# State-space tables moved from GpSimd to VectorE, V copies to ScalarE, and four modulation panels behind the key norm, in a hybrid MLA and S5 layer on eight cores

## The chip, the cores and the metric

The kernel runs on all eight cores of one Trainium2 chip. Every core computes 64 of the 512 latent tokens (66 rows with a neighbour on each side for the convolution) and repeats what all tokens share. The metric is the device time of the slowest core in microseconds. The engines are TensorE (PE), VectorE (DVE), ScalarE (ACT), GpSimd (POOL) and SyncE (SP), which issues nearly all loads.

## The reference

One layer, cut to what matters:

```python
mod = silu(c) @ w_mod + b_mod                 # six vectors of 1024: sh1 sc1 g1 sh2 sc2 g2 (ctx: from c_ctx)
h  = rmsnorm(x)  * (1 + sc1) + sh1            # 512 latent tokens; ctx: 256, with csh1, csc1
cq, ckv, kr, u, gl = split(h @ w_in)          # 384, 256, 32, 512, 2048 columns
q  = rope(rmsnorm(rmsnorm(cq) @ w_uq))        # 8 heads of 64+32
k, v = split(rmsnorm(ckv) @ w_ukv);  k = rope(rmsnorm([k, kr]))
a  = softmax(q k^T) v @ w_o                   # keys: latent and context tokens
xs = scan(lam_bar * state + b_bar * u)        # S5: 32 groups, 64 complex states, both directions
s  = glu(gelu(C xs + d_skip * u) @ w_glu)
x  = x + g1 * ((sigmoid(ga) * a + sigmoid(gs) * s) @ w_out)
x  = x + g2 * conv_ffn(rmsnorm(x) * (1 + sc2) + sh2)   # w_up, 3-tap conv, silu gate, w_down
```

All is float32.

## The kernel before, in words

**Panels.** The weights are 84 panels of 1 MB or less, loaded by SP in the order of STREAM: `mod1` (first third of w_mod, products on PE), `ckv`, `kr`, `mod2` (16 panels of w_mod, multiplied and summed on DVE, one instruction per half panel, line 1192), `u`, `cq`, `ukv`, `uq`, `gate`, `wo`, `glu`, `wout`, `up`, `down`. A ring of six slots of 8 KB per partition holds them up to `cq`; then five, then three (0 to 2), since tables come to lie in the others. `positions()` gives each panel the slot that GIVEN_BACK says is free first, and SP issues the load only when the slot's last panel is `used`. From N_LATE on, panels take late slots (LATE), each free once a semaphore has its count.

**S5 by chunks of 8 tokens.** 96 chunks of context and latent tokens, 32 groups in four blocks b. Each block needs tables of powers of lambda: E (rotations per chunk, `e_table(h)`: EE[0] for blocks 0 and 1, EE[1] for 2 and 3; 7 levels of 6 instructions, doubling the chunks), BP (B with the turns, 12 instructions of 512 elements) and CP (C with the turns, 12 of 576). POOL also prepares zp (the factors of E), BB (the scaled B), rotates q, and makes diagonals for the gates.

**Order.** Each engine's order is the order of its code, with semaphores between them. Load phase: DVE makes the powers of lambda and the norm's factors, PE turns x and multiplies mod1, DVE and ACT make xnT with the gains. PE: latent (`kvw`) products, u products, cq, twelve tiles of ukv, uq, five gate panels, the turned q (`q_T`), then per head the turned keys (`k_T`), with three gate panels between heads. DVE: 16 mod2 panels, then BP1, the root for cq, then per ukv tile the copy of V, a reduction and one part of CP1; the root of q (`qst_ready`), the key norm (`k_ready`), copies of qT and of half of each head's kT. POOL: BP0, E0, BP2, CP0, rotation of q, E1, CP2, CP3, BP3. Then attention per head (scores, row maximum on DVE, exp on ACT, turned probabilities, product with V).

**State-space part.** Per block PE turns u (`turn_u`) and BP (`turn_bp`), makes the chunk kernels from CP (`kernels_of_chunks`), the products (`products_of_u`), and the outputs of the block before (`outputs`). DVE: four products with E (W, tmpA, tmpB), chunk kernels Kf, two sums, two scans, eight short products, four SBD (`state_ready`). ACT copies u, the windows and the `decays`. SP sends Kf to a scratch and back as TTm. Then wo, glu, merge, wout, 22 up panels, 11 down.

## Time and profile before

| | |
|---|---|
| median of 3 runs | 452.95 us (452.12 to 454.46) |
| profiled execution | 453.24 us, span of its slowest core 451.4 us |
| cores | 447.0 to 451.4 us, granted clock 0.947 to 0.958 |
| busy | PE 366.6, DVE 291.9, POOL 221.6, ACT 163.7 us |
| DMA | 97.34 MB, mean 216 GB/s |

The span is cut into stages by what PE does: load phase to 53 us, latent and u products to 122, cq, ukv, uq and gates to 194, turned keys to 212, attention to 234, state-space part to 310, then the panels of wo to down to the end. Busy time alone doesn't say what sets the end: in each stage one looks for the engine that the others wait for. Times of rows are from the span's start.

### The profile page before, as it was taken

Reading aid. Unit: us, or ns where it says so; the run is one execution under the profiler, and the core shown is the slowest. Engines: PE = TensorE matmul, PEld = TensorE weight load, DVE = VectorE, ACT = ScalarE, POOL = GpSimd, SP = SyncE. Lnnn points to the kernel's source line nnn. Section 1 sums busy time; section 2 is a strip of 40 time slices with the busy share of each in tenths; the row PEclk is TensorE's granted clock in tenths of the full one; section 3 lists DMA queues with packets and bytes.
Section 4 is the critical chain, followed back from the end, with each engine's and each line's share of the span. In section 5 each row is a group of like instructions: output and inputs, shape, how many; then the busy total and the mean of one; then the engine's idle time right before and its main releaser. Section 6 shows DMA issues by size and latency. Waiting matters only on the chain.

```text
span 451.4 us, 6761 instructions; the slowest of 8 cores (447.0 to 451.4 us)
## 1 busy us (share of the span) xinstructions
PE 366.6 (81%) x2487; PEld 243.0 (54%) x2487; DVE 291.9 (65%) x644; ACT 163.7 (36%) x365; POOL 221.6 (49%) x258
## 2 busy tenths in 40 slices
PE   0148799999882499989986729869997999999995
PEld 0036577544350145656575628835365878888731
DVE  6740463998899999942675985996325466666511
ACT  2565401410120133123566435312233475566310
POOL 1193099999999997999989970101000000000000
PEclk9999889999997599989999958989999899999999
DMA  7999969999994006631900321589999999999400
GB/s 207 320 347 279 327 139 327 323 321 317 289 289 163 1 0 229 213 118 24 280 25 1 71 46 26 148 215 336 338 346 343 341 340 333 319 337 343 178 1 23
DMA packets 22979, 97.34 MB, mean 216 GB/s; under 512 B 3584, under 2 KB 9568, under 8 KB 12962
## 3 DMA queue, kind: packets, MB, share of 16 engines
q1 hardware_dynamic: 22002, 95.20, 66.2%
q10 hardware_dynamic: 944, 1.70, 1.0%
q8 instruction: 20, 0.33, 0.3%
q14 instruction: 13, 0.11, 0.1%
HBM read 94.57 MB, written 2.33 MB: 215 GB/s over the span
## 4 chain that ended last, share of the span: by engine, by line
PE 41%; DVE 10%; issue 4%; ACT 2%; DVEq 0%; ACTq 0%
PE ps L1551 26%; PE ps L1937 4%; PE ps L1727 2%; DVE W L1431 2%; PE ps L1918 2%; DVE W L1086 2%; PE ps L1777 2%; DVE SBD L1086 1%; PE ps L1716 1%; DVE tmpB L1086 1%; DVE tmpA L1086 1%; PE ps L1863 1%; PE ps L1736 1%; PE ps L1836 1%; PE ps L1822 1%
## 5 line engine op out<-in xcount | busy, mean ns | idle before, releaser
L1192 DVE SCALAR_TENSOR_TENSOR ring<-ring,c_row 128x1024 f32<-128x1024 f32 x32 | 49.6, 1569 | 14.4 <-DMA ring<-in_panels 13.8
L1094 DVE SCALAR_TENSOR_TENSOR cv<-ps,VEC,cv 128x64 f32<-128x64 f32 x88 | 23.0, 282 | 32.2 <-ACT cv L1057 30.6
L1551 PE MATMUL ps<-ring,h2T 128*67 128x256 f32 x176 | 41.9, 381 | 0.3 <-DVE ring_lo L482 0.3
L1551 PE MATMUL ps<-ring,xnT 128*128 128x512 f32 x96 | 41.5, 592 | 0.0
L1551 PE MATMUL ps<-ring,hoT 128*66 128x256 f32 (+1 forms) x160 | 35.5, 381 | 2.5 <-DMA ring<-in_panels 2.5
L1551 PE MATMUL ps<-ring,ckv 128*128 128x512 f32 x48 | 23.6, 650 | 16.0 <-DVE V L1090 15.2
L1551 PE MATMUL ps<-up_hi,h2T_hi 128*67 128x256 f32 x88 | 29.2, 332 | 2.9 <-DVE ring_lo L482 2.9
L1593 PE MATMUL ps<-ring,cs 128*32 128x256 f32 x128 | 10.3, 447 | 25.3 <-DMA ring<-in_panels 24.5
L1551 PEld LDWEIGHTS ps<-ring,hoT 128*66 128x66 f32 x160 | 22.7, 143 | 14.8 <-issue 4.0
L1551 PEld LDWEIGHTS ps<-ring,xnT 128*128 128x128 f32 x96 | 18.2, 190 | 22.1 <-issue 22.0
L1551 PEld LDWEIGHTS ps<-ring,h2T 128*67 128x67 f32 x176 | 23.0, 140 | 10.7 <-ACT Usb L1048 0.4
L638 POOL TENSOR_TENSOR pt<-E,zp 128x512 f32<-128x512 f32 (+5 forms) x28 | 28.2, 1006 | 0.0
L1645 PE MATMUL ps<-kvw,xnT 128*128 128x288 f32 x96 | 26.3, 440 | 1.6 <-DVE xnT L1091 1.6
L482 DVE TENSOR_TENSOR ring_lo<-ring,up_hi 128x1024 fp32r<-128x1024 f32 x22 | 26.6, 1218 | 0.0
L1551 PEld LDWEIGHTS ps<-ring,ckv 128*128 128x128 f32 x48 | 9.8, 210 | 28.6 <-DVE V L1090 17.0
L1551 PE MATMUL ps<-ring_lo,h2T_hi 128*67 128x256 f32 x88 | 25.1, 285 | 0.0
L1551 PE MATMUL ps<-up_hi,h2T_lo 128*67 128x256 f32 x88 | 25.1, 285 | 0.0
L763 POOL TENSOR_TENSOR gdiag<-ident,modb 128x1024 f32<-128x1024 f32 x2 | 3.8, 1902 | 42.0 <-PE ps L1863 25.0
L1645 PEld LDWEIGHTS ps<-kvw,xnT 128*128 128x128 f32 x96 | 19.9, 209 | 7.5 <-issue 1.6
L638 POOL TENSOR_TENSOR E<-E,zp 128x512 f32<-128x512 f32 (+5 forms) x28 | 22.5, 805 | 2.2
L1048 ACT ACTIVATE Usb<-ps,row_scale 67x256 f32<-67x256 f32 x22 | 10.3, 469 | 35.8 <-PE ps L1551 35.8
L476 ACT ACTIVATE up_hi<-ring 128x1024 fp32r<-128x1024 f32 x22 | 23.1, 1049 | 0.0
(272 smaller groups left out, 867.0 us busy)
## 6 DMA issues: line engine op xcount, KB each, us to landing
ring<-in_panels SPq DMA_DIRECT2D x78, 1024.0 KB, 17.3
xall<-in_x SPq DMA_DIRECT2D x1, 2048.0 KB, 14.7
TTm<-kf_scratch SPq DMA_DIRECT2D x32, 64.0 KB, 2.7
u_scratch<-ust ACTq DMA_DIRECT2D x6, 256.0 KB, 9.2
ring<-in_panels SPq DMA_DIRECT2D x2, 768.0 KB, 11.3
ustage<-u_scratch SPq DMA_DIRECT2D x8, 192.0 KB, 4.6
ring<-in_panels SPq DMA_DIRECT2D x2, 576.0 KB, 10.4
xall<-in_ctx SPq DMA_DIRECT2D x1, 1024.0 KB, 18.8
```

Source lines behind the costliest of these rows:

```text
L476: act.activation(up_hi[f % 4][:, :], ring[SLOT[n]][:, PW // 2:], ACT.Copy).then_inc(up_hi_ready, 1)
L482: dve.tensor_tensor(ring_lo[SLOT[n]][:, PW // 2:], ring[SLOT[n]][:, PW // 2:], up_hi[f % 4][:, :].bitcast(F32), ALU.subtract).then_inc(up_ ...
L638: ch(pool.tensor_tensor(o_, x_.to_broadcast(shape), y_.to_broadcast(shape), ALU.mult))
L1048: act.activation(Usb[f % 3][:, :], own_bank("up", f)[0:ROWS + 1, 0:256], ACT.Identity, scale=row_scale[:, 0:1]).then_inc(up_read, 1)
L1086: return V_.tensor_tensor(o_, x_, y_, op)
L1094: return V_.scalar_tensor_tensor(out=o_, in0=x_, scalar=s, in1=y_, op0=op0, op1=op1)
L1192: ins = V_.scalar_tensor_tensor(out=w[:, i, :] if last else vjunk[:, :], in0=w[:, i, :], scalar=1.0, in1=c_[:, :], op0=ALU.mult, op1=ALU.m ...
L1431: ch(V_.tensor_tensor_scan(w, decays, w, 0.0, ALU.mult, ALU.add))
L1551: ins = pe.matmul(out_, w_, x_, start=(first and i == 0), stop=(last and i == len(wx) - 1))
L1593: ins = pe.matmul(bank[6 + p % 2][g:g + 32, 0:256], cs[:, k, :], w[:, k, :], start=k < 4, stop=k >= 4)
L1645: ins = pe.matmul(bank[t][:, 0:KVL + ROPE], xnT[:, k, P * t:P * t + P], kvw[:, k, :], start=k == 0, stop=k == KD - 1)
L1937: ins = pe.matmul(bank[4][OWN * half:OWN * half + OWN, :], actT[:, k, :], w[:, kk, 512 * half:512 * half + 512], start=k == 0, stop=k == K ...
```

## The change

1. E0 is built by DVE (`e_level`) in the load phase, once POOL has zp (`zp_ready`), ahead of the gains. 2. BP0 and BP1 are built by DVE (`bp_half`), a half of one direction behind each of the mod2 panels 3 to 10. 3. BP2 by DVE behind the key norm, and then the last four mod2 panels (12 to 15) and gain2, ahead of the copies of qT and kT. 4. CP0 by DVE, two parts behind the kT copy of each of six heads. 5. V is copied by ACT in the ukv tiles. 6. All eight gate panels stand ahead of the turned q and keys on PE, and share ring slots 0 to 2 with the last four mod2 panels. 7. POOL keeps zp, BB, the rotation of q, E1, CP2, CP3, BP3; E1 starts at `k_ready`. 8. c (broadcast) and b are loaded behind mod1, the small tables later; wo moves from the ring to late slots, loaded within the state-space part. 9. CP3 and U1, PT1, Pm1, decay1 lie in ring slots 0 and 1; U2 has a place of its own and no longer waits for block 0's states, nor does decay1.

```diff
-STREAM = ["mod1"] * 6 + ["ckv", "kr"] + ["mod1"] * 2 + ["mod2"] * 2 + ["u"] * 2 + ["mod2"] * 14 + ["cq"] * 2 + ["ukv"] + ["uq"] * 2 \
-    + ["gate"] * 8 + ["wo"] * 2 + ["glu"] * 4 + ["wout"] * 4 + ["up"] * KF + ["down"] * (KF // 2)
+STREAM = ["mod1"] * 6 + ["ckv", "kr"] + ["mod1"] * 2 + ["mod2"] * 3 + ["u"] * 2 + ["mod2"] * 9 + ["cq"] * 2 + ["ukv"] + ["uq"] * 2 \
+    + ["gate"] * 5 + ["mod2", "gate"] * 3 + ["mod2"] + ["wo"] * 2 + ["glu"] * 4 + ["wout"] * 4 + ["up"] * KF + ["down"] * (KF // 2)
...
-N_CQ, N_MID, N_LATE = STREAM.index("cq") + 2, STREAM.index("gate") + 2, STREAM.index("glu")
-
-LATE = ((197.375, "v_mm", 2), (113, "y_mm", 2), (122, "u_group", 3 * NB), (130, "u_group", 3 * NB), (97, "v_mm", 3),
-        (181.25, "y_mm", 3), (168, "bp_T", 16), (138, "v_mm", 4), (189.375, "y_mm", 4), (105, "yown_ready", 2))
-LATE_RING = {1: ("y_mm", 4), 3: ("state_ready", 16), 4: ("state_ready", 16), 5: ("state_ready", 16)}
+N_CQ, N_MID, N_LATE = STREAM.index("cq") + 2, STREAM.index("gate") + 4, STREAM.index("wo")
+
+LATE = ((151.5, "v_mm", 1), (197.375, "v_mm", 2), (113, "y_mm", 2), (122, "u_group", 3 * NB), (130, "u_group", 3 * NB),
+        (97, "v_mm", 3), (181.25, "state_ready", 8), (168, "bp_T", 16), (138, "y_mm", 3), (189.375, "y_mm", 4), (105, "yown_ready", 2))
+LATE_RING = {0: ("y_mm", 4), 1: ("y_mm", 4), 2: ("v_mm", 4), 3: ("state_ready", 16), 4: ("state_ready", 16), 5: ("state_ready", 16)}
...
-LATE_TURN = list(LATE_SLOTS)[:8] + [0, 2, 3, 4, 5, 1] + list(LATE_SLOTS)[8:]
+LATE_TURN = list(LATE_SLOTS)[1:9] + [2, 3, 4, 5, 0, 1] + list(LATE_SLOTS)[9:]
...
-        if n >= STREAM.index("wo"):
+        if N_MID < n < N_LATE and stage == "mod2":
             slots.remove(1)
...
-        s = LATE_TURN[(n - N_LATE) % len(LATE_TURN)] if n >= N_LATE else min(slots, key=release)
+        s = LATE_SLOTS[0] if n == N_LATE else LATE_TURN[(n - N_LATE - 1) % len(LATE_TURN)] if n > N_LATE else min(slots, key=release)
...
-        BP_kb = (189.375, 197.375, 97, 138)
+        BP_kb = (189.375, 197.375, 97, 16)
...
-        U_ = [at(f"U{i}", kb, [P, GB, NK]) for i, kb in enumerate((147.125, 8, 180.25))]
+        U_ = [at(f"U{i}", kb, [P, GB, NK]) for i, kb in enumerate((147.125, 9, 142))]
-        decay_ = [at(f"decay{i}", kb, [P, 2, PB, NK]) for i, kb in enumerate((76.25, 177.25))]
+        decay_ = [at(f"decay{i}", kb, [P, 2, PB, NK]) for i, kb in enumerate((76.25, 12))]
...
-            sp.dma_start(c_row[:, :], a["c"].rearrange("(o n) -> o n", o=1).to_broadcast([P, D])).then_inc(c_in, 16)
...
+                if n == N_OF["mod2"][0]:
+                    sp.dma_start(c_row[:, :], a["c"].rearrange("(o n) -> o n", o=1).to_broadcast([P, D])).then_inc(c_in, 16)
+                if n == N_OF["uq"][0]:
+                if n == N_OF["gate"][0]:
...
-                if n == N_OF["wo"][0]:
-                    sp.wait_ge(k_T, 2 * H)
...
-                if b == 2:
-                    load(N_LATE)
-            for n in range(N_LATE + 1, len(STREAM)):
+                if b >= 1:
+                    load(N_LATE + b - 1)
+            for n in range(N_LATE + 3, len(STREAM)):
...
+            pool.tensor_copy(zp[:, :, :, 0:1], zp[:, :, :, 0:1]).then_inc(zp_ready, 1)
...
-            bp_table(0)
-
-            pool.wait_ge(mod1_T, MOD1_PE)
-            e_table(0)
-
-            pool.wait_ge(kv_done, LAT_TILES + U_TILES)
-            bp_table(2)
-
-            for i in range(3):
-                pool.wait_ge(u_out[i], 16 * (NT // 3))
-            cp_table(0)
-
...
+            pool.wait_ge(k_ready, 1)
-            pool.wait_ge(o_mm, H)
+            used(pool, last_of(0, N_LATE))
+            used(pool, last_of(1, N_LATE))
+            used(pool, last_of(2, N_LATE))
...
+                act.activation(V[t // 2][:, 256 * (t % 2):256 * (t % 2) + 256].rearrange("p (h e) -> p h e", h=4),
+                               bank[t % 4][:, :].rearrange("p (h e) -> p h e", h=4)[:, :, NOPE:], ACT.Identity,
+                               scale=rl[:, t // 2:t // 2 + 1]).then_inc(v_copy, 1)
...
-            for p in range(5):
+            for p in range(8):
...
-                if h in (1, 3, 5):
-                    gate_tile(5 + h // 2)
...
-                if d == 0 and b == 2:
-                    act.wait_ge(state_ready, 4)
...
-                    act.wait_ge(e_ready, 2)
+                    act.wait_ge(e_ready, 1)
+                    act.wait_ge(eD_ready, 1)
-                    act.wait_ge(state_ready, 4 * max(b - 1, 1))
+                    act.wait_ge(decay_ready, 3 * b)
+                    if b >= 2:
+                        act.wait_ge(state_ready, 4 * b - 4)
...
+            V_.wait_ge(zp_ready, 1)
+            E = EE[0]
+            ch(V_.memset(E[:, :, 0, :, 0:1], 1.0))
+            ch.step(V_.memset(E[:, :, 1, :, 0:1], 0.0))
+
+            def e_level(i):
+
+                at_ = 1 << i
+                n = min(at_, NK - at_)
+                e = [E[:, :, r] for r in range(2)]
+                sh = [P, 2, 8, n]
+                zr, zi = (zp[:, i, r, 0:16].rearrange("p (b x) -> p b x", b=2)[:, :, :, None].to_broadcast(sh) for r in range(2))
+                t1 = btmp[:, 0:16 * n].rearrange("p (b x k) -> p b x k", b=2, x=8)
+                new, old = slice(at_, at_ + n), slice(0, n)
+                ch(tt(e[0][:, :, :, new], e[0][:, :, :, old], zr, ALU.mult))
+                ch.step(tt(t1, e[1][:, :, :, old], zi, ALU.mult))
+                ch.step(tt(e[0][:, :, :, new], e[0][:, :, :, new], t1, ALU.subtract))
+                ch(tt(e[1][:, :, :, new], e[1][:, :, :, old], zr, ALU.mult))
+                ch.step(tt(t1, e[0][:, :, :, old], zi, ALU.mult))
+                ins = tt(e[1][:, :, :, new], e[1][:, :, :, new], t1, ALU.add)
+                if at_ + n == NK:
+                    ins.then_inc(eD_ready, 1)
+                else:
+                    ch.step(ins)
+
+            for i in range(7):
+                e_level(i)
+
...
+            def bp_half(b, d, r):
+
+                pr, sh = slice(PB * b, PB * b + PB), [P, PB, 8, GC]
+                br, bi = (BB[:, s, d, pr, None, :].to_broadcast(sh) for s in range(2))
+                turns = [LP[:, s, 0:9, :].rearrange("p q (d m) -> p d m q", d=2)[:, d, pr, :] for s in range(2)]
+                lr, li = ((v[:, :, 0:8] if d == 0 else v[:, :, ::-1][:, :, 1:9])[:, :, :, None].to_broadcast(sh) for v in turns)
+                o_ = BP_[b][:, r, d].rearrange("p m (q c) -> p m q c", c=GC)
+                t1 = btmp[:, 0:512].rearrange("p (m q c) -> p m q c", m=PB, c=GC)
+                ch(tt(o_, bi if r else br, lr, ALU.mult))
+                ch.step(tt(t1, br if r else bi, li, ALU.mult))
+                ins = tt(o_, o_, t1, ALU.subtract if r else ALU.add)
+                if r:
+                    ins.then_inc(bpD_ready, 1)
+                    V_.wait_ge(bpD_ready, 2 * b + d + 1)
+                else:
+                    ch.step(ins)
+
...
+                if q == 3:
+                    V_.wait_ge(bb_ready, 2)
+                if q >= 3:
+                    bp_half((q - 3) // 4, (q - 3) // 2 % 2, (q - 3) % 2)
...
-            rsqrt(rl[:, :], stk[:, :], stl[:, :])
-            for q in range(9, 16):
+            rsqrt(rl[:, :], stk[:, :], stl[:, :], last=rl_ready)
+            V_.wait_ge(rl_ready, 1)
+            for q in range(9, 12):
...
-            V_.wait_ge(mod2_used, 16)
-            ch.step(tt(modb[:, 16:48, 0], modb[:, 16:48, 0], VEC[:, V_BMOD + 16:V_BMOD + 48], ALU.add))
-            stt_(gain2[:, :], modb[:, 32:40, 0], 1.0, VEC[:, V_N2:V_N2 + 8], ALU.add, ALU.mult).then_inc(gain2_ready, 1)
-
-            V_.wait_ge(bp_ready, 2)
...
+                if q < 11:
+                    bp_half(1, 1, q - 9)
...
-                V_.wait_ge(k_read, t + 1)
-                ts(V[t // 2][:, 256 * (t % 2):256 * (t % 2) + 256].rearrange("p (h e) -> p h e", h=4),
-                   bank[t % 4][:, :].rearrange("p (h e) -> p h e", h=4)[:, :, NOPE:], rl[:, t // 2:t // 2 + 1]).then_inc(v_copy, 1)
                 V_.wait_ge(k_sq, t + 1)
+                if t == UKV_TILES - 1:
+                    V_.wait_ge(k_read, UKV_TILES)
...
-                cp1_part(t)
+                cp_part(1, t)
...
+            for d in range(2):
+                for r in range(2):
+                    bp_half(2, d, r)
+            for q in range(12, 16):
+                mod2_panel(q)
+            V_.wait_ge(mod2_used, 16)
+            ch.step(tt(modb[:, 16:48, 0], modb[:, 16:48, 0], VEC[:, V_BMOD + 16:V_BMOD + 48], ALU.add))
+            stt_(gain2[:, :], modb[:, 32:40, 0], 1.0, VEC[:, V_N2:V_N2 + 8], ALU.add, ALU.mult).then_inc(gain2_ready, 1)
+            for i in range(3):
+                V_.wait_ge(u_out[i], 16 * (NT // 3))
...
+                if h < 6:
+                    for i in range(2):
+                        ch.wait()
+                        cp_part(0, 2 * h + i)
...
-            for p in range(5):
+            for p in range(8):
...
-                if h in (1, 3, 5):
-                    own_product("gate", 5 + h // 2, hoT, KD)
```

DVE in the load phase, from the scaling of x to the gains (E_153 is E0, gain the modulation's gains). Before:

```order
L1094 SCALAR_TENSOR_TENSOR sty<-stt,sty 128x7
L1090 TENSOR_SCALAR xall<-xall,sty 128x1024 x4
L1086 TENSOR_TENSOR modb<-ps,VEC 128x32
L1094 SCALAR_TENSOR_TENSOR gain_89<-modb,VEC 128x8 x2
L1091 TENSOR_SCALAR xnT<-xnT,gain_89,modb 128x256
```

and now:

```order
L1081 TENSOR_SCALAR xall<-xall,sty 128x1024 x4
L1199 MEMSET E_153 128x2x8
L1200 MEMSET E_153 128x2x8
L1077 TENSOR_TENSOR E_153<-E_153,zp 128x2x8
L1077 TENSOR_TENSOR btmp<-E_153,zp 128x16
L1077 TENSOR_TENSOR E_153<-E_153,btmp 128x2x8
...
L1077 TENSOR_TENSOR E_153<-E_153,zp 128x2x8x32
L1077 TENSOR_TENSOR btmp<-E_153,zp 128x512
L1077 TENSOR_TENSOR E_153<-E_153,btmp 128x2x8x32
L1077 TENSOR_TENSOR modb<-ps,VEC 128x32
L1085 SCALAR_TENSOR_TENSOR gain_91<-modb,VEC 128x8 x2
```

42 instructions and two fills (the rows of the first and the last level stand here in part) have come between the scaling of x and the sums for the gains.

DVE behind the key norm: the last row of the key norm (ksb) to the first copy of a head's key (kT). Before:

```order
L1086 TENSOR_TENSOR ksb<-ksb,stq 128x48x64
L1086 TENSOR_TENSOR ksb<-krg,stq 128x48x32
L1342 COPY qT_115<-ps 96x264
L1342 COPY qT_116<-ps 96x264
L1345 COPY kT_183<-ps 96x256
```

and now (BP_157 is BP2; ring_51 is slot 2, ring_49 slot 0):

```order
L1077 TENSOR_TENSOR ksb<-krg,stq 128x48x32
L1077 TENSOR_TENSOR BP_157<-BB,LP 128x512
L1077 TENSOR_TENSOR btmp<-BB,LP 128x512
L1077 TENSOR_TENSOR BP_157<-BP_157,btmp 128x512
...
L1183 SCALAR_TENSOR_TENSOR ring_51,modb<-ring_51,c_row 128x1024 x2
L1183 SCALAR_TENSOR_TENSOR ring_49,modb<-ring_49,c_row 128x1024 x4
L1183 SCALAR_TENSOR_TENSOR ring_51,modb<-ring_51,c_row 128x1024 x2
L1077 TENSOR_TENSOR modb<-modb,VEC 128x32
L1085 SCALAR_TENSOR_TENSOR gain_92<-modb,VEC 128x8
L1371 COPY qT_117<-ps 96x264
L1371 COPY qT_118<-ps 96x264
L1374 COPY kT_185<-ps 96x256
```

Twelve table instructions, eight of mod2 and two for gain2 stand between the key norm and qT.

SP's loads at the end of the ring. Before, the last four gate panels, the loads of u and the two of wo:

```order
L503 DMA ring2_51<-in_panels 128x2048 [waits own_done]
L503 DMA ring0_49<-in_panels 128x2048 [waits own_done]
L503 DMA ring1_50<-in_panels 128x2048 [waits own_done]
L503 DMA ring2_51<-in_panels 128x2048 [waits own_done]
L530 DMA ustage_196<-u_scratch 96x512 [waits u_out1,u_out2,u_out0,k_T]
L530 DMA ustage_196<-u_scratch 96x512 x7
L503 DMA ring0_49<-in_panels 128x2048 [waits own_done]
L503 DMA ring2_51<-in_panels 128x2048 [waits own_done]
```

and now, mod2[12], gate5, mod2[13], gate6, mod2[14], gate7, mod2[15] and the loads of u:

```order
L499 DMA ring2_51<-in_panels 128x2048 [waits own_done]
L499 DMA ring1_50<-in_panels 128x2048 [waits own_done]
L499 DMA ring0_49<-in_panels 128x2048 [waits own_done]
L499 DMA ring2_51<-in_panels 128x2048 [waits mod2_used]
L499 DMA ring0_49<-in_panels 128x2048 [waits mod2_used]
L499 DMA ring1_50<-in_panels 128x2048 [waits own_done]
L499 DMA ring2_51<-in_panels 128x2048 [waits own_done]
L528 DMA ustage_198<-u_scratch 96x512 [waits u_out1,u_out2,u_out0,k_T]
L528 DMA ustage_198<-u_scratch 96x512 x7
```

gate6 now waits for DVE's mod2[12] (the slot ring2), and mod2[15] for PE's gate6; wo has left the ring.

## Rows read from the trace of the kernel before

**Rows 1.** Busy time by stages: stretch, length, engines with instruction counts, clock, DMA.

```profile
143.00:152.60 9.60, 0.00 (x0) 0.00 (x0) 9.15 (x14) 0.00 (x0) 9.21 (x9) 0.50 0.00 0
...
194.00:212.00 18.00, 17.49 (x96) 12.62 (x96) 4.18 (x11) 5.90 (x12) 16.67 (x27) 0.91 0.10 41
...
241.60:265.40 23.80, 12.34 (x172) 11.02 (x171) 22.94 (x28) 11.30 (x22) 22.94 (x17) 0.89 0.29 55
...
265.40:284.85 19.45, 15.84 (x240) 14.04 (x241) 11.83 (x25) 11.65 (x26) 3.40 (x3) 0.78 0.13 24
...
284.85:296.95 12.10, 7.81 (x175) 7.05 (x172) 11.78 (x26) 3.12 (x8) 1.90 (x1) 1.00 0.56 147
```

**Rows 2.** Who waited for whom on PE up to 320 us: total, times, longest.

```profile
PE ps L1551 <- DVE V L1090: 15.2, 1, 15.2
...
PE ps L1822 <- ACT U L909: 13.0, 3, 11.3
```

**Rows 3.** Timeline of PE: start, duration, what, count, idle before.

```profile
49.16 1.07 PE L1593 MATMUL ps<-ring,cs 128*32 128x256 f32 x16 [1.29 <-DMA ring<-in_panels]
...
87.51 34.50 PE L1551 MATMUL ps<-ring,xnT 128*128 128x512 f32 x80
...
130.80 7.13 PE L1551 MATMUL ps<-ring,ckv 128*128 128x512 f32 x16 [0.74 <-DMA ring<-in_panels]
...
169.51 4.03 PE L1551 MATMUL ps<-ring,cqT 128*66 128x384 f32 x12
...
195.47 5.24 PE L1551 MATMUL ps<-ring,hoT 128*66 128x256 f32 x16
...
201.86 3.62 PE L1551 MATMUL ps<-ring,hoT 128*66 128x256 f32 x16
```

**Rows 4.** Timeline of DVE, the same columns.

```profile
51.70 0.19 DVE L1086 TENSOR_TENSOR modb<-ps,VEC 128x32 f32<-128x32 f32 x1 [21.32 <-PE ps L1599]
...
81.01 2.00 DVE L1192 SCALAR_TENSOR_TENSOR ring<-ring,c_row 128x1024 f32<-128x1024 f32 x1
...
95.15 1.23 DVE L1192 SCALAR_TENSOR_TENSOR ring<-ring,c_row 128x1024 f32<-128x1024 f32 x1
...
145.39 1.02 DVE L1086 TENSOR_TENSOR own_st<-own_st 66x1 f32<-66x1 f32 x1
...
157.06 1.04 DVE L1086 TENSOR_TENSOR CP<-CP,dtmp 128x576 f32<-128x576 f32 x1
...
158.74 1.05 DVE L1086 TENSOR_TENSOR CP<-CT,LP 128x576 f32<-128x576 f32 x1
...
178.27 0.16 DVE L1094 SCALAR_TENSOR_TENSOR qst<-qst 66x8 f32<-66x8 f32 x1
...
188.93 3.36 DVE L1086 TENSOR_TENSOR ksb<-ksb,stq 128x3072 f32<-128x3072 f32 x1
...
192.20 1.80 DVE L1086 TENSOR_TENSOR ksb<-krg,stq 128x1536 f32<-128x1536 f32 x1
...
289.53 0.95 DVE L1086 TENSOR_TENSOR W<-W,tmpA 128x768 f32<-128x768 f32 x1
```

**Rows 5.** DVE's groups from 124.5 to 143.05 us: busy, mean ns, idle before.

```profile
L1086 DVE TENSOR_TENSOR btmp<-BB,LP 128x512 f32<-128x512 f32 x4 | 6.2, 1543 | 0.0
```

**Rows 6.** Timeline of POOL.

```profile
34.98 0.46 POOL L565 TENSOR_TENSOR zp<-zp,TMP 128x32 f32<-128x32 f32 x2
...
55.65 0.86 POOL L565 TENSOR_TENSOR BB<-Bld,TMP 128x256 f32<-128x256 f32 x1 [13.13 <-DMA Bld<-in_b]
...
217.06 1.22 POOL L638 TENSOR_TENSOR CP<-CT,LP 128x576 f32<-128x576 f32 x1
...
267.61 1.27 POOL L665 TENSOR_TENSOR BP<-BP,pt 128x512 f32<-128x512 f32 x1
```

**Rows 7.** Loads of panels by SyncE: issue to landing.

```profile
DMA to landing us min/median/max: 5.7/16.8/33.1
```

**Rows 8.** ACT's group of squares in the key-value stage, whole span.

```profile
L866 ACT ACTIVATE sqt<-ps 128x256 f32<-128x256 f32 x12 | 4.6, 383 | 31.7 <-DVE stq L1289 20.7 <-PE ps L1551 11.0
```

102 lines of the change are left out of this document (44 added, 58 removed).

## The prediction

> **What bounds the kernel now.** I read the busy time by stages first, then who waited for whom on TensorE (PE), then the timelines of PE, VectorE (DVE) and GpSimd (POOL) at the places that stood out. Three stretches have a gap that the change can reach. From 53 to 122 us PE runs without one, with the latent products and then those of u, up to 122.0 [rows 3]. Behind them PE stands 15.2 us for a V copy of DVE [rows 2], because DVE is still making the table BP1 (12 instructions of some 1.54 us, 18.6 us [rows 5]) and then a reciprocal root whose tiny steps take 1.0 us each instead of 0.2 [rows 4]. POOL is busy all the while (9.2 of the last 9.6 us [rows 1]). The third is the state-space part: its first block lasts 23.8 us and its second 19.4 us where the third, with POOL idle but for one instruction, lasts 12.1 us [rows 1]; PE waits 11.3 us there for a copy by ScalarE (ACT), which itself waits for DVE's block 0 [rows 2]. From about 310 us to the end PE is the bound and nothing of the change touches it.
>
> **From the start to the u products.** c_row (512 KB) leaves the head of the queue, which at the load phase's rate is some 1.5 us earlier for the last mod1 panel, on which PE waited until 49.16 [rows 3]. But DVE now builds E0 ahead of the gains. It can start when POOL's zp is done, 35.5 us [rows 6], so about 36.0. E0 is 7 levels of 6 instructions over 16 to 512 elements, 9120 elements in all. The rows give 0.19 us for 32 elements and 0.95 for 768, which is 0.15 us plus 0.8 us per 768 [rows 4]; with overlap of neighbours a level is 0.9 us and its elements, so 6.3 + 9.5 = 15.8 us, up to 51.8. The sums for the gains came at 51.70 before, after 21.3 us of idle DVE [rows 4]. The 1.5 us that the queue gives are thus eaten, and b is now loaded ahead of the mod2 panels, so POOL's BB instructions, which waited for it until 55.65 [rows 6], come at about 50.5 and share the memory with E0's last level and the gains. I take +1.5 us (from -1.5, all of it hidden, to +4, the small steps at 1.0 us each). u ends at 123.5.
>
> **To the key norm.** The mod2 panels come sooner, since eleven small loads no longer stand ahead of them. DVE needs 2.4 us a panel with POOL idle (1.23 us each half, against 2.0 beside POOL [rows 4]) and 2.1 us for each of eight half tables of BP0 and BP1 (three of 0.68): 12 x 2.4 + 8 x 2.1 + 2.4 for rl = 48 us, from 57 and one wait of some 3 us to about 110. That hides behind PE with 13 us to spare; without that cover it would be late by what exceeds it. PE goes on: cq 5.3 us without the 1.5 us wait, twelve tiles of the key-value product at 7.13/4 = 1.78 us [rows 3] minus overlap, 21.2 with the transposes, uq 4.0: it ends at 154.0, against 173.4. ACT's copies, three a tile now at 0.38 each [rows 8], and DVE's reduction and CP part (1.2) fit in 1.75 us, so moving V costs nothing; its cover is PE's tile, and without it an ACT slower than that would add its excess twelve times. q's root comes 3.5 us later (5.0 before, to 178.4 [rows 4]): 157.5. From there the key norm took 15.6 us to 194.0 beside POOL's rotation of q [rows 1, 4], which starts at the same event again: **k_ready at 173.1**, 20.9 us earlier.
>
> **Behind the key norm**, the place that decides. Before, DVE went straight to the copies of qT and kT. Now BP2, four mod2 panels and gain2 stand ahead of them, and two of these panels can't be loaded ahead: gate6 takes the ring slot of mod2[12], and mod2[15] the slot of gate6. So a chain runs DVE, queue, PE, queue, DVE:
> BP2, 12 instructions. POOL starts its long E1 at k_ready, with short instructions first, behind which DVE gets 0.8 each (bounds 0.68 and 1.55 [rows 5]): 9.5 us, to 182.6. mod2[12]: 2.4, 185.0. Loading gate6: the shortest load of a panel landed 5.7 us after its issue [rows 7], 5.8 with the semaphore: 190.8. PE has by then stood since gate5, 13 us; after 15 us of idling its clock was granted at 0.50 [rows 1], and a gate panel begun at low clock took 5.24 us against 3.62 [rows 3], of which only a part was low. I take 6.0 (3.6 to 7.2): 196.8. Loading mod2[15]: 5.8, 202.6. Its two halves beside POOL's 512-element instructions: 4.1 [rows 4], 206.7. modb and gain2 1.1, qT 0.8: the first kT copy starts at **208.6**, where before the stage began at 194.0.
> Then each of six heads holds two parts of CP0. A 576-element part took 1.04 us where small work of DVE stood between (pace 1.70 us), a 512-element one 1.54 back to back [rows 4, 5]; alone it would be 0.75. I take 1.6 for each with its copy, 19.2, and 0.8 for the last two heads: 228.6. Before, this stage was set by PE (17.5 of 18.0 us busy [rows 1], three gate panels within) and ended at 212.0. **Shift +16.6 us.**
> PE then starts the scores from long idling; for the clock 1.5 us (0 to 2.5). Attention is unchanged. The state-space part starts 18.1 us later, at 259.7.
>
> A rule of the Trainium skill (SBUF — State Buffer, section "SBUF: two separate sides") speaks of the place above: DVE with two SBUF inputs and GpSimd hold a port pair in turn, each for its whole instruction. By it a CP part would cost its own time and a whole one of POOL's, where the pace in the rows was 1.55 to 1.70 [rows 4, 5]; what that makes of the sum is worked out from rows in the rival "full turns".
>
> **The state-space part.** POOL's list is now E1, CP2, CP3, BP3 from 173: E1 took 31 us before, up to 217.06 [rows 6]; here about 39, half of it beside DVE, to 212; CP2 beside CP0 21, to 233; CP3 16; BP3 10: done near 259, against 268.9 [rows 6], just as DVE's block 0 begins. Block 0 then costs like the third: 12.1 - 0.4 for the turn + 0.9 for a second kernel copy + 0.6 waiting = 13.2 instead of 23.8. U2 has its own place and decay1 no longer waits for block 0, so ACT runs ahead; block 1 still waits 1.2 for its products and 4.3 for outputs(0) on PE instead of 7.3: 17.6 instead of 19.45. Gain 10.6 + 1.8 = **12.4 us** (4 if POOL ends 10 us into block 0; 14 at best). wo is loaded within this part, its two panels between the small transfers, needed 20 us later; glu0 one block later, needed 12 us after it lands. Both cost nothing.
>
> **Sum.** +18.1 - 12.4 = +5.7 us. The profiled execution took 453.24 us (span 451.4 and 1.8 around it), 0.3 above the median of 452.95, so the forecast is 458.7 us.
>
> **Rivals.**
> Free tables (not slower): POOL and DVE hardly disturb each other behind the key norm. Speaks for it: DVE's large instruction at 188.93 ran 3.36 us, its undisturbed rate, while POOL stood [rows 4]. Against: BP1's 1.54. Price: 12 CP parts at 0.85 instead of 1.6, -9.0; BP2 -1.3; mod2[15] -1.6; POOL stays hidden: 5.7 - 11.9 = -6.2, 446.8. It decides below 1.1 us a part: there the sum is zero.
> Shorter chain (no change): E0 fits fully (-1.5), gate6 at high clock (-2.4), no cold scores (-1.5): +0.3, 453.3.
> Full turns: each CP part waits out one POOL instruction (1.22 us here [rows 6], 1.4 the longest kind) and then takes its own 0.75 with a gap, 1.95 in all: 12 x 0.35 = +4.2, and POOL's own list grows by as much into block 0, +2: 465. For it speaks BP1, where both ran at one pace; against it that this pace was under the sum of both.
> POOL late: E1 takes 10 us more than I gave it, BP3 ends 10 us into block 0, and up to 8 us of the gain go back: 466. For it: E1's short instructions each wait for one of DVE's; against: DVE idles some 12 us behind the key norm.
> The change not doing what it says: if V or the gains wait, e.g. c_row lands behind the last mod1 panel and holds ACT's half of xnT, 2 to 3 us more on everything: 461, within the range.
>
> **How the numbers follow.** Chances: forecast with its neighbours (455.5 to 462) 0.40; free tables 0.22; no change 0.17; full turns 0.11; POOL late 0.10. 0.5% (2.3 us) is about what the measurement tells from no change. Faster by more: the free tables and the outer end of the shorter chain, 0.24. Within: 0.20. Slower: 0.56. The range goes from 446 (free tables) to 467 (POOL late); the forecast's own is 454 to 463.
>
> **What would show it.** Right: PE without a wait for V; k_ready near 173; DVE waiting about 6 us for mod2[14] and again for mod2[15] behind it, PE 13 us for gate6; the first kT copy near 208 and the last near 228; CP0 parts of 1.3 us or more; block 0 near 13 us. Wrong: a first kT copy before 200, CP parts below 1.0 us, E0 ending after 54, POOL still busy 10 us into block 0, or u ending later than 126.

## The result, and the profile after

The changed kernel takes 461.84 us in the median of four runs (460.9 to 463.05), the kernel before 452.95; the ratio is 1.019, with a 95% interval of 1.015 to 1.024. That is slower by 7 to 11 us, where the forecast said 5.7 slower and 458.7 us. The profiled execution took 462.30 us, its span is 460.5, against 453.24 and 451.4 before: 9.1 us of span to explain. Times and ratios here and below leave out the executions in a slower state, in which the cores of a die were granted a lower clock (as one of the kernel before, of 466.26 us).

Busy time of the changed kernel by stages, in the columns of [rows 1] (attention has moved later by 17 us, the state-space part by 22):

```profile
173.00:207.60 34.60, 14.49 (x68) 9.04 (x68) 22.38 (x33) 2.32 (x5) 32.47 (x41) 0.76 0.46 159
207.60:229.00 21.40, 8.94 (x37) 6.31 (x37) 21.03 (x21) 4.84 (x7) 20.77 (x13) 0.50 0.05 14
229.00:256.20 27.20, 25.93 (x177) 15.64 (x178) 14.26 (x41) 12.73 (x27) 26.11 (x22) 0.76 0.16 48
263.20:276.40 13.20, 10.25 (x136) 9.24 (x138) 12.25 (x28) 11.93 (x25) 0.30 (x1) 1.00 0.23 60
276.40:293.35 16.95, 15.44 (x282) 14.10 (x280) 11.86 (x27) 10.78 (x24) 0.00 (x0) 1.00 0.42 114
293.35:305.40 12.05, 7.78 (x173) 7.01 (x168) 11.75 (x26) 3.13 (x8) 1.90 (x1) 0.91 0.57 161
```

The first line is the stretch from the ready keys to the first kT copy, in which PE works 14.5 of 34.6 us. The second is the kT stage: where PE was busy 17.5 of 18.0 us before [rows 1], it is now busy 8.9 of 21.4 at a granted clock of 0.50, and VectorE is busy throughout. The third is attention. The last three are blocks 0, 1 and 2 of the state-space part: the first two took 23.80 and 19.45 us before [rows 1].

Who waited for whom on PE in the first 320 us (total, times, longest):

```profile
PE ps L1627 <- DMA ring<-in_panels: 22.1, 3, 13.3
PE ps L1585 <- DMA ring<-in_panels: 15.9, 3, 12.4
PE ps L1750 <- DVE kT L1374: 15.7, 6, 6.0
PE ps L1679 <- DVE xnT L1082: 7.0, 1, 7.0
...
PE ps L1854 <- ACT U L897: 2.4, 3, 0.9
```

The 15.2 us for a V copy and the 13.0 us for U [rows 2] have gone (2.4 of the latter are left). In their place stand 12.4 us for the panel of gate6, 15.7 us for kT copies and 7.0 us for xnT at the start. PE's timeline at four of these places:

```profile
190.43 5.44 PE L1585 MATMUL ps<-ring,hoT 128*66 128x256 f32 x16 [12.37 <-DMA ring<-in_panels]
...
211.52 1.49 PE L1750 MATMUL ps<-ident,ksb 128*96 128x128 f32 x6 [1.85 <-DVE kT L1374]
...
228.98 5.36 PE L1759 MATMUL ps<-kT,qT 96*66 96x384 f32 x8 [2.22 <-DVE kT L1374]
...
243.00 1.46 PE L1759 MATMUL ps<-kT,qT 96*66 96x384 f32 x4
```

A score product takes 5.36/8 = 0.67 us at the start of attention and 1.46/4 = 0.37 once the clock is back. And VectorE's timeline:

```profile
53.23 1.09 DVE L1077 TENSOR_TENSOR E<-E,btmp 128x512 f32<-128x512 f32 x1
54.25 0.18 DVE L1077 TENSOR_TENSOR modb<-ps,VEC 128x32 f32<-128x32 f32 x1
...
55.04 5.46 DVE L1082 TENSOR_SCALAR xnT<-xnT,gain,modb 128x256 f32<-128x256 f32 x8
...
130.31 0.16 DVE L1077 TENSOR_TENSOR own_st<-own_st 66x1 f32<-66x1 f32 x1 [20.65 <-ACT cq_junk L844]
...
193.75 1.53 DVE L1183 SCALAR_TENSOR_TENSOR ring<-ring,c_row 128x1024 f32<-128x1024 f32 x1 [7.25 <-DMA ring<-in_panels]
...
201.67 1.22 DVE L1183 SCALAR_TENSOR_TENSOR ring<-ring,c_row 128x1024 f32<-128x1024 f32 x1 [4.38 <-DMA ring<-in_panels]
...
207.63 0.41 DVE L1374 COPY kT<-ps 96x256 f32<-96x256 f32 x1
207.96 1.55 DVE L1077 TENSOR_TENSOR CP<-CT,LP 128x576 f32<-128x576 f32 x1
```

It waits 7.25 us for mod2[14] and 4.38 for mod2[15], the panels behind gate6 in the ring, while 20.65 us of idling stand ahead of the cq statistics at 130.31: the four late panels were put where VectorE is needed, and it idles where they could have been.

### The profile page after: what moved, and what is told of

The parts are those of the page before. It is cut to its first block, busy times and chain, and to the rows that moved or that the text cites. A ratio compares the mean times of both kernels' runs of the same rounds, so it can differ in the third digit from the quotient of the medians.

```text
span 460.5 us, 6773 instructions; the slowest of 8 cores (455.0 to 460.5 us)
## 1 busy us (share of the span) xinstructions
PE 372.7 (81%) x2487; PEld 245.8 (53%) x2487; DVE 299.4 (65%) x712; ACT 167.9 (36%) x377; POOL 127.1 (28%) x179
## 4 chain that ended last, share of the span: by engine, by line
PE 61%; DVE 25%; issue 4%; DMA 3%; POOL 3%; ACT 3%; DVEq 0%; ACTq 0%
PE ps L1585 39%; PE ps L1679 6%; PE ps L1969 4%; PE ps L1759 3%; DVE CP L1077 3%; DVE E L1077 3%; DMA ring<-in_panels 3%; DVE btmp L1077 2%; PE ps L1950 2%; POOL zp L562 2%; PE ps L1809 2%; POOL TMP L562 1%; DVE ring L1183 1%; DVE dtmp L1077 1%; PE ps L1868 1%
## 5 line engine op out<-in xcount | busy, mean ns | idle before, releaser
L1183 DVE SCALAR_TENSOR_TENSOR ring<-ring,c_row 128x1024 f32<-128x1024 f32 x32 | 40.9, 1288 | 12.5 <-DMA ring<-in_panels 11.6
L1585 PEld LDWEIGHTS ps<-ring,xnT 128*128 128x128 f32 x96 | 18.2, 190 | 22.1 <-issue 22.0
L1627 PE MATMUL ps<-ring,cs 128*32 128x256 f32 x128 | 10.3, 447 | 22.9 <-DMA ring<-in_panels 22.1
L562 POOL TENSOR_TENSOR qsb<-qsb,qst 66x768 f32<-66x768 f32 x1 | 1.5, 1547 | 96.8 <-DVE qst L1085 96.8
L1679 PEld LDWEIGHTS ps<-kvw,xnT 128*128 128x128 f32 x96 | 19.7, 206 | 12.8 <-issue 7.1
L1750 PE MATMUL ps<-ident,ksb 128*96 128x128 f32 x48 | 10.4, 383 | 15.7 <-DVE kT L1374 15.7
L1585 PE MATMUL ps<-ring,ckv 128*128 128x512 f32 x48 | 21.0, 593 | 0.0
L1969 PE MATMUL ps<-ring,actT 128*64 128x512 f32 x88 | 19.3, 595 | 0.0
```

The lines of the kernel that those rows point to most:

```text
L562: return pool.tensor_tensor(o_, x_, y_, op)
L1183: ins = V_.scalar_tensor_tensor(out=w[:, i, :] if last else vjunk[:, :], in0=w[:, i, :], scalar=1.0, in1=c_[:, :], op0=ALU.mult, op1=ALU.m ...
L1585: ins = pe.matmul(out_, w_, x_, start=(first and i == 0), stop=(last and i == len(wx) - 1))
L1679: ins = pe.matmul(bank[t][:, 0:KVL + ROPE], xnT[:, k, P * t:P * t + P], kvw[:, k, :], start=k == 0, stop=k == KD - 1)
L1750: ins = pe.transpose(bank[2 * (h % 2) + t // 4][0:QK, P * (t % 4):P * (t % 4) + P], ksb[:, t, h, :], ident[:, :])
L1969: ins = pe.matmul(bank[4][OWN * half:OWN * half + OWN, :], actT[:, k, :], w[:, kk, 512 * half:512 * half + 512], start=k == 0, stop=k == K ...
```

## The experiments

Each edit is made on the changed kernel unless it says otherwise. E1 to E4 ran on one chip, the two repetitions with E5 and E6 on a second, E7 to E10 on a third; the ratios are against the kernel before on the same chip. The times of E1 to E4 can't be set beside the rest, for a reason that the repetitions and E7 brought out (below), and the changed kernel itself was not run on their chip; so of them mainly lengths of stages are used. Profiles are those of the slowest core, where nothing else is said.

### E1: the last four modulation panels ahead of cq

```
-STREAM = ... ["mod2"] * 9 + ["cq"] * 2 ... + ["gate"] * 5 + ["mod2", "gate"] * 3 + ["mod2"] + ["wo"] * 2 ...
+STREAM = ... ["mod2"] * 13 + ["cq"] * 2 ... + ["gate"] * 8 + ["wo"] * 2 ...
-for q in range(9, 12):    # then BP2 behind the key norm, then mod2 12 to 15, modb, gain2
+for q in range(9, 16):    # modb, gain2 behind them; BP2 stays behind the key norm
```

> Edit on the changed kernel: the last four modulation panels (mod2[12] to [15]) go back ahead of cq, in the loads' order and on VectorE, where VectorE idles 20.7 us; the eight gate panels stand in a row again; everything else of the change stays. Theory A (the chain key norm, key tables, panel product gives back a slot, gate6 load, gate6, slot, mod2[15] load, mod2[15] sets the start of the kT stage): the chain goes, the first kT copy comes when the key tables (181.5 us) and the eight gates are done, at 182 to 187 us instead of 207.6, and the span falls by 20 to 25 us, to about 437. Rival B (the DMA is the bound: 16 panels ahead of cq take 84% and more of the queue, so cq, ukv, uq and the gates land later by the 14 us that four panels take): cq starts at 135 to 138 instead of 124.5, the kT stage starts at 195 to 200, and the span is near 450. Rival C (POOL's table list, which ends at 263.5 in any case, then takes the end): the kT stage starts at 185, but the state-space part waits for the tables of block 2 and 3, and the span falls by under 10 us.

Measured: 455.39 us, ratio 1.005 (1.004 to 1.007). That looked like rival B. But the profile doesn't show a later load: it shows the kv and u products themselves ending at 133.4 instead of 124.6 us, with PE busy all the time. Its first kT copy came at 201.0 us, where E3 and E4, which keep the chain of panels and ran on the same chip, have it at 216.9 and 217.7: 16 us are there already. The run's numbers left the cause of its late u products open.

### E2: the CP0 parts left out

```
 if h < 6:
-    for i in range(2):
-        cp_part(0, 2 * h + i)
+    # h == 0 and h == 1: a memset of half of CP0 each
```

> Edit on the changed kernel: the twelve CP0 instructions between the kT copies are left out (the second rotation table of block 0 isn't computed; two memsets fill its place, so the numbers of the result mean nothing). Theory A (the parts set the pace of the kT stage, 1.56 us each beside POOL, and PE's idling there leaves the scores at the low clock for 4.9 us): the eight heads take about 8 to 10 us instead of 21, the span falls by 12 us if the low clock stays (PE was already low from 173 us on) and by up to 17 us if it goes too. Rival B (the kT stage is bound by the copies and transposes, the parts only fill the gaps): under 3 us. Of what is won, the state-space part may give nothing back, as POOL's list ends at 263.5 us, 4 us into block 0 as it would then stand at 250: up to 3 us lost there.

Measured: 456.06 us, ratio 1.006 (1.004 to 1.008). The kT stage took 8.3 us (216.5 to 224.8) and attention 22.3 (224.8 to 247.1), both as theory A has it: 13 and 4.7 us less than in E4, which has them unchanged on the same chip. Its time is 15 us under E4's.

### E3: PE kept busy in the kT stage

```
 for h in range(H):
     ...six key transposes...
+    if h == 0:
+        pe.wait_ge(gate_read, 8)
+    for _ in range(4):
+        pe.matmul(bank[7][:, 0:256], ident[:, :], VEC[:, 0:256], start=True, stop=True)
```

> Edit on the changed kernel: behind each head's six key transposes PE does four more products of 256 columns into an unused bank (constants times constants, read by nobody), in time in which it waits for VectorE. Theory A (the first scores take 5.36 us for eight instead of half of that because TensorE idled in the kT stage, 4.9 us of the attention stage's 27.2 against 22.3): the granted clock is back at its upper level before the scores, the stage takes 22 to 24 us, the span falls by 3 to 5 us. Rival B (the longer attention stage has another cause, POOL's tables beside VectorE's maxima and copies): the clock is higher and the stage still takes 26 us or more; span within 1 us. Rival C: the added products delay the transposes, kT stage longer by 2 us or more.

Measured: 468.98 us, ratio 1.035 (1.032 to 1.038). The kT stage and attention of E3:

```profile
216.90:238.20 21.30, 16.78 (x84) 13.57 (x84) 21.03 (x21) 4.84 (x7) 20.67 (x13) 0.92 0.08 20
238.20:260.60 22.40, 20.08 (x177) 12.88 (x177) 14.33 (x41) 12.63 (x27) 21.54 (x18) 1.00 0.18 53
```

and of E4, in which nothing was done about them:

```profile
217.70:239.00 21.30, 8.91 (x36) 6.30 (x37) 20.96 (x21) 4.84 (x7) 20.67 (x13) 0.50 0.05 14
239.00:266.00 27.00, 25.76 (x176) 15.63 (x176) 14.20 (x40) 12.74 (x27) 25.90 (x22) 0.77 0.17 49
```

The kT stages are equally long (so rival C falls: the added products fitted), the granted clock before the scores is 0.92 against 0.50, and attention is 4.6 us shorter with the same work beside it. The other cores say the same: from the first score product to the last product with V it is 22.2 us on all eight cores of E3 and 23.6 to 27.1 on those of E4. So the longer attention of the changed kernel (27.2 us, 22.3 before) is the clock's; rival B falls. The fall of the total that theory A asks for isn't shown: 468.98 us can't be set against 462 (see E7), and E4 (471.36) has an edit of its own.

### E4: the last level of the first rotation table behind the normalised inputs

```
-for i in range(7):
+for i in range(6):
     e_level(i)
 ...gains, xnT, hoT...
+e_level(6)
```

> Edit on the changed kernel: the seventh and last level of the first rotation table (six instructions, 5.5 us) stands behind the normalised inputs (xnT, hoT) on VectorE instead of ahead of them. Theory A (the start is late by 2.6 us because E0 ends at 54.25 us, past the last mod1 product at 46.7): modb starts at 48.7, the kv products start 3 to 5 us earlier than 56.27, the u products end near 121 and cq starts earlier by as much; the span falls by 2 to 4 us. Rival B (the xnT instructions are slow beside POOL's BB products, 5.46 us for eight instead of 3.2, which then lies wholly beside them): start earlier by under 2 us. Rival C (the panels of mod2 then start later and the DMA loads of u with them): u ends at 124.6 as before or later, span the same.

Measured: 471.36 us, ratio 1.039 (1.033 to 1.045). PE's wait for xnT fell to 2.7 us (8.2 in E3, whose start is the changed kernel's) and its kv products began at 54.5 instead of 56.8, but the u products ended at 131.5 against 131.4. Inconclusive here; E10 repeats it.

### The two kernels once more

> The changed kernel as it is, once more. In the four experiments before this the granted clock between 62 and 125 us was 0.84 to 0.90 where the first profile of the changed kernel has 1.00, and the u products ended at 131 to 133 us instead of 124.6, whatever the edit. Theory P (the clock belongs to the chip or the hour, not to the edits): this run has the same 0.84 to 0.90 there, u ends at 131 to 133, the key norm is ready near 183 instead of 173, the first kT copy comes at 216 to 218 and the span is 468 to 472, so that E3 gained nothing or a little over it, E4 nothing, E1 and E2 15 us each. Rival Q (each edit brought the lower clock with it, as the common loads or the power of VectorE and PE together are changed): this run has 1.00 there again and a span near 460.

> The kernel before as it is, once more, for its profile beside the run above. The runs of it beside the four experiments had mean clocks of 0.917 to 0.935 against 0.947 to 0.958 in the first profile, at the same time (453.7 us). Theory P: its clock between 62 and 125 us is 0.85 to 0.90 too, and its u products end some 8 us later than 122.0, but VectorE's work up to 145 us and its V copies hide that, so k_ready (194.0) and the kT stage move by under 2 us. Rival Q: its clock is 1.00 there.

Measured: the changed kernel 462.51 us, ratio 1.020 (1.012 to 1.027), the kernel before 453.69. Both repeat their first profiles up to here: clock 1.00 from 62 to 125 us, u products up to 124.8 and 122.0, first kT copies at 209.1 and 195.2. For this chip theory P is wrong, as it asked for the lower clock in this very run.

In one place the repetition of the changed kernel differs. Its kT stage has the clock at 0.50 again, but the scores come back to full speed sooner:

```profile
230.60 5.16 PE L1759 MATMUL ps<-kT,qT 96*66 96x384 f32 x8 [2.40 <-DVE kT L1374]
...
236.07 1.46 PE L1759 MATMUL ps<-kT,qT 96*66 96x384 f32 x4
```

Eight score products are slow here and not sixteen, and attention takes 24.0 us, 1.8 more than before. Over the eight cores, attention (first score product to last product with V) takes 23.5 to 27.1 us in the first profile of the changed kernel and 24.0 to 27.1 in the second, against 22.2 on every core of the kernel before: the clock's price varies from core to core between 1.3 and 4.9 us, and the slowest core of the first profile had the high end of it. Whether Q is right was decided by E7, which is E1 unchanged.

### E7: E1 on another chip

> E1 once more (mod2[12] to [15] ahead of cq, the gates in a row). E1 ran where the granted clock of the kv and u stages was 0.84 to 0.90, which the changed kernel itself doesn't show (1.00 there, on two chips), so its 455.4 us can't be set beside the changed kernel's 462.5. If the clock is 1.00 in this run: theory A (the chain costs what it adds ahead of the kT stage): gates end near 182 to 185, the first kT copy at 184 to 186 instead of 207.6, kT stage 20 us, scores from 205, attention 24 to 27 us; time 440 to 444, so 19 to 22 us under the changed kernel and 5 to 9 above E6. Rival B: the time stays above 450, and the chain was worth less than half of what it adds. If the clock is 0.84 to 0.90 again: 455, as before.

Measured: 439.84 us, ratio 0.969 (0.966 to 0.972), for the kernel that took 455.39 us as E1. In E1, 2.5 us of the stage on the slowest core, and the 80 products of u on the timeline of core 0:

```profile
95.00:97.50 2.50, 2.50 (x6) 0.99 (x5) 2.16 (x11) 0.70 (x2) 0.00 (x0) 0.81 0.85 318
```

```profile
91.97 40.02 PE L1582 MATMUL ps<-ring,xnT 128*128 128x512 f32 x80
```

The same two in E7 (slowest core, core 0):

```profile
95.00:97.50 2.50, 2.50 (x8) 1.06 (x7) 2.29 (x8) 0.60 (x1) 0.00 (x0) 1.00 0.83 239
```

```profile
88.25 34.50 PE L1582 MATMUL ps<-ring,xnT 128*128 128x512 f32 x80
```

PE was busy 2.50 of 2.50 us in both; the clock granted was 0.81 in the one and 1.00 in the other, and the u products took 40.0 against 34.5 us. From 70 to 80 us all eight cores of E1 were granted 0.81 or 0.82, all eight of E7 1.00. So for E1 rival Q is wrong too: its edit did not bring the lower clock, and neither did E4's, which E10 has on another chip at 1.00. It came with that chip or that hour (the runs can't tell which). The edits of E2 and E3, which lie behind 125 us, were not repeated elsewhere. The Trainium skill (TensorE: Matmul & The Clock Gate, section "Part 1: The HAM clock gate") describes a limit that takes a whole die to 13/16 of the clock once three of its cores run dense products; 13/16 is 0.81, neither of the clock's two usual levels (1.2 and 2.4 GHz), and E1's row agrees. The other two chips granted 1.00 to the same products on all eight cores, so there the measurement differs from the rule.

On its own stages E7 answers what E1 was for (the stretches are the kT stage, attention, and the state-space part from VectorE's first W to the gated sum):

```profile
184.70:197.50 12.80, 6.31 (x42) 4.41 (x40) 12.48 (x20) 5.38 (x9) 12.17 (x13) 0.83 0.00 0
197.50:224.70 27.20, 25.90 (x177) 15.71 (x178) 14.16 (x41) 13.12 (x28) 26.02 (x23) 0.76 0.23 60
231.70:303.00 71.30, 56.12 (x780) 42.59 (x781) 64.15 (x108) 30.20 (x66) 33.91 (x23) 0.90 0.52 153
```

The first kT copy comes at 184.7 instead of 207.6, and the time is just under theory A's 440 to 444 us: theory A. The chain of gates and ring slots was worth 22.9 us of the path. What theory A missed: the kT stage takes 12.8 us where it expected 20. The twelve CP0 parts are the same, but at this point POOL is only at the smaller levels of E1, and VectorE's parts take 0.74 to 1.06 us. One of them, and the instruction of POOL's beside it:

```profile
191.34 0.90 DVE L1076 TENSOR_TENSOR dtmp<-CT,LP 128x576 f32<-128x576 f32 x1
```

```profile
190.65 0.98 POOL L710 TENSOR_TENSOR E<-E,pt 128x128 f32<-128x128 f32 x1
```

So the price of a part hangs on what POOL does beside it. The scores start 31.5 us earlier than in the changed kernel, and the state-space part gives back 9.4 of them (see the table below).

### E5: POOL's list only behind the kT stage

```
-pool.wait_ge(k_ready, 1)
+pool.wait_ge(kT_D, H)
 e_table(1); cp_table(2); cp_table(3); bp_table(3)
```

> Edit on the changed kernel: POOL begins its list (the second half of the first rotation tables E1, then CP2, CP3, BP3) only when VectorE has made the last kT copy, instead of at k_ready; VectorE has the stretch of BP2, mod2[12] to [15], the kT copies and the CP0 parts for itself. Theory A (POOL's instructions slow VectorE's beside them): CP0 parts take 0.7 to 0.8 us instead of 1.56, mod2[15]'s second half 1.2 instead of 2.2, kT stage 10 to 12 us instead of 21; the chain of panels ends at the same time but for 1 us, since it waits for loads. POOL's list of 90 us then ends near 310 to 315 and blocks 1 to 3 wait for its tables: span up by 20 us and more over the kernel as it is. Rival B (the parts take 1.56 us by themselves, because of their strided operands): kT stage still 20 us. Only the first can be read from the stages; the span tells the price of a late POOL.

Measured: 469.59 us, ratio 1.035 (1.029 to 1.041); list done at 296.5 instead of 263.5. VectorE's timeline, and then the kT stage:

```profile
204.57 0.74 DVE L1077 TENSOR_TENSOR CP<-CT,LP 128x576 f32<-128x576 f32 x1
205.35 0.76 DVE L1077 TENSOR_TENSOR dtmp<-CT,LP 128x576 f32<-128x576 f32 x1
```

```profile
204.20:215.80 11.60, 8.92 (x36) 6.28 (x36) 11.30 (x21) 3.92 (x7) 0.04 (x1) 0.50 0.00 0
```

The same instruction on the same shape takes 0.74 us with POOL still and 1.55 beside it, and the stage 9.8 us less (11.6 against 21.4). Theory A holds; B falls. The first kT copy comes at 204.2, 3.4 us earlier where 1 us was expected. The total went up by 7 us and not by the 20 expected: the state-space part began 13 us earlier (W at 249.7), and of a list 33 us later only about 20 us were paid (82 us from W to the gated sum instead of 62). The late POOL was over-priced.

### E8: CP0 made by POOL again

```
 pool: ... BB ...
+for i in range(3):
+    pool.wait_ge(u_out[i], 16 * (NT // 3))
+cp_table(0)
 ...rotation of q...
 DVE: for h in range(H): copy kT[h]
-    if h < 6: cp_part(0, 2 * h), cp_part(0, 2 * h + 1)
```

> Edit on the changed kernel, one part of it undone: CP0 is made by POOL between the last store of u and the query norm, as before the change, and the kT copies stand alone on VectorE; mod2[12] to [15] stay between the gates. Theory A (parts and chain add up): first kT copy at 207.6 as in the changed kernel, kT stage 6 to 8 us instead of 21, attention 22 to 26 us by the clock; time 445 to 450, 13 to 17 under the changed kernel, and under the kernel before by 1% at least. Rival B (the tables on the kT copies were hidden by something that then ends last, such as POOL's E1 and CP2): 455 or more.

Measured: 446.11 us, ratio 0.983 (0.979 to 0.988). The kT stage and attention:

```profile
207.80:214.90 7.10, 5.93 (x37) 5.37 (x38) 3.27 (x9) 3.77 (x7) 6.79 (x7) 0.76 0.00 0
214.90:237.20 22.30, 20.06 (x177) 12.83 (x177) 14.24 (x41) 13.70 (x28) 21.44 (x18) 1.00 0.25 73
```

Undoing this one part alone turns the change from 2% slower into 1.7% faster. 14.3 us come from the kT stage and 4.9 from attention, whose clock is now 1.00, although PE stood for gate6 and for the first kT copy as in the changed kernel; 2.8 go back in the state-space part.

### E9: V copied by VectorE again

```
 DVE, each tile:
-V_.wait_ge(k_sq, t + 1)
+V_.wait_ge(k_read, t + 1)
+V[t] <- bank[t % 4] * rl      (and ACT's copy removed)
```

> Edit on the changed kernel, one part of it undone: VectorE copies the twelve tiles of V again (0.47 us each before) ahead of each tile's sum, in place of ScalarE. Theory A (the ukv stage is PE's now, 21 us for twelve tiles, 1.75 each; VectorE would have 0.47 + 0.42 + 0.75 = 1.64 per tile and just fits): ukv ends at 151 to 152.5 instead of 150.7, time up by 0 to 2 us: what set the stage at 39 us before was not the V copies but what stood ahead of them on VectorE and POOL beside it. Rival B (the hand-over through VectorE, with POOL idle beside it, delays each bank by 0.3 us and more): ukv ends at 154 or later, k_ready as much later, time up by 3 us or more, as the chain of key norm, panels and kT hangs on it.

Measured: 461.64 us, ratio 1.017 (1.014 to 1.020), beside 1.019 and 1.020 of the changed kernel: no difference. VectorE's two groups in the stage:

```profile
L1077 DVE TENSOR_SCALAR V<-ps,rl 128x256 f32<-128x256 f32 x11 | 5.3, 482 | 1.9 <-ACT ksb L855 1.9
L1306 DVE TENSOR_REDUCE stq<-sqt 128x4 f32<-128x256 f32 x11 | 4.5, 407 | 0.0
```

The copies take 0.48 us as they did before, and the stage ends at 150.5 instead of 150.7. So what had held V for 15.2 us [rows 2] was what stood ahead of it on VectorE (BP1 and the root), not who copies.

### E6: E1 and E8 together

The edits of E1 and of E8, on the changed kernel.

> Edit on E1 (mod2[12] to [15] ahead of cq, gates in a row): the second table of block 0, CP0, goes back to POOL, between the last store of u (near 130 us) and the query norm, where POOL is idle in the changed kernel; the kT stage has the copies alone. Theory A (E1's remaining cost is the kT stage's twelve parts beside POOL, 17 us for eight heads): POOL has CP0 ready by 150 to 155 us, the kT stage takes 8 to 10 us, the scores start 8 us earlier than in E1, and the time is 445 to 448 us, against 455.4 of E1 and 453.7 before. Its price: CP1 parts on VectorE beside POOL 1.4 instead of 0.8 us each, of which ukv's tiles of 1.8 us (2.0 at the lower clock) hide most. Rival B (the state-space part then waits for POOL's list, which ends near 273 us as in E1): W starts at 244 but block 2 or 3 waits for CP3 and BP3, and 4 us or less of the 8 stay: 451 us or more.

Measured: 435.27 us, ratio 0.959 (0.953 to 0.965), the fastest of all and 10 to 13 us under the forecast of theory A, which started from E1's time on the other chip. Its kT stage, its attention and its state-space part, and below them the last row of CP0 on POOL's timeline:

```profile
186.00:191.50 5.50, 4.90 (x43) 4.02 (x41) 3.33 (x8) 4.68 (x9) 4.87 (x13) 1.00 0.00 0
191.50:213.80 22.30, 20.08 (x176) 12.83 (x177) 14.23 (x40) 13.73 (x28) 21.28 (x21) 1.00 0.27 73
220.90:298.50 77.60, 57.86 (x781) 43.34 (x781) 68.76 (x108) 30.20 (x67) 43.78 (x29) 0.87 0.48 142
```

```profile
149.63 1.80 POOL L683 TENSOR_TENSOR CP<-CP,pt 128x576 f32<-128x576 f32 x1
```

CP0 is ready at 151.4, inside the 150 to 155 expected. The state-space part gives time back, as rival B has it, but not in rival B's way. It starts 42.3 us earlier than in the changed kernel (220.9 against 263.2) and lasts 77.6 us instead of 62.2, with VectorE busy 68.8 of them instead of 50.6. In neither does the profile show an engine waiting for a table of POOL's in this part (nor in E5, whose list ended at 296.5); TensorE waits for VectorE (14.7 us in E6, 4.3 in the changed kernel), and VectorE's instructions are longer. Two groups of them in E6:

```profile
L1462 DVE TENSOR_TENSOR_SCAN W<-decay,W 128x768 f32<-128x768 f32 x8 | 17.3, 2205 | 0.1
L1080 DVE TENSOR_TENSOR SBD<-tmpA,tmpB 64x80 f32<-64x80 f32 x16 | 7.8, 484 | 0.5
```

and in the changed kernel:

```profile
L1465 DVE TENSOR_TENSOR_SCAN W<-decay,W 128x768 f32<-128x768 f32 x8 | 13.6, 1744 | 0.1
L1077 DVE TENSOR_TENSOR SBD<-tmpA,tmpB 64x80 f32<-64x80 f32 x16 | 3.8, 237 | 0.5
```

The products of VectorE with one input in PSUM (W from ps and E) took 0.95 us in both.

### E10: E6 and E4 together

> E6 and E4 together: mod2 ahead of cq, CP0 on POOL, and the last level of the first rotation table behind the normalised inputs on VectorE. Theory A (E0 delays the start by its overhang over the last mod1 product): kv starts 2 to 4 us earlier than E6's 55.0, u ends 2 us earlier and the time is 432 to 434 against 435.3. Rival C (mod2's panels, 5 us later on VectorE, give their slots back later, so the loads of the last panels, cq and ukv come later): 435 to 438.

Measured: 438.74 us, ratio 0.966 (0.963 to 0.969): no gain over E6's 0.959 (0.953 to 0.965), likely a loss. PE:

```profile
50.98 26.09 PE L1678 MATMUL ps<-kvw,xnT 128*128 128x288 f32 x96 [1.63 <-DVE xnT L1085]
...
125.09 6.75 PE L1584 MATMUL ps<-ring,hoT 128*66 128x192 f32 x32 [5.50 <-DMA ring<-in_panels]
```

The kv products start at 50.98 instead of 55.0 and the u products end at 119.6 instead of 122.9. But cq starts at 125.1 as in E6 (125.0), behind 5.5 us of waiting for its panel: the panel came at the same time in both, so an earlier start was worth nothing. The result is rival C's, though the loads came no later, as C has it, but only no earlier. The ukv stage then takes 25 us instead of 21, with one wait of 2.2 us for a V copy of ACT; no run shows why.

## Where the time went

From the profiled spans, in us (the state-space part is counted from its first product W to the gated sum by ACT):

| | before | changed | E7 | E8 | E6 |
|---|---|---|---|---|---|
| keys ready | 194.0 | 173.0 | 174.4 | 175.1 | 176.4 |
| first kT copy | 195.0 | 207.6 | 184.7 | 207.8 | 186.0 |
| first scores | 212.2 | 229.0 | 197.5 | 214.9 | 191.5 |
| first W | 241.6 | 263.2 | 231.7 | 244.2 | 220.9 |
| POOL's list done | 268.9 | 263.5 | 262.8 | 264.1 | 262.1 |
| gated sum begins | 316.2 | 325.4 | 303.3 | 309.2 | 298.5 |
| state-space part | 74.6 | 62.2 | 71.6 | 65.0 | 77.6 |
| span | 451.4 | 460.5 | 438.8 | 444.3 | 434.0 |

The state-space part is the shorter the later it starts, with POOL's list done at 262 to 264 us in all kernels with the change's tables. So the 12.4 us that it gains in the changed kernel are not all the change's merit: E6 has the same code there, and takes 3 us longer than before, since it starts while POOL still has 41 us to do. Of the 42.3 us that E6 wins ahead of it, 15.4 are given back so. That it is POOL's instructions beside VectorE's, and not its tables coming late, is read from E6's profile (above: no wait for POOL's tables, and VectorE busy 18.2 us longer with the same 108 instructions); no run tested it by an edit.

## Why the prediction was right, and where not

**Start: +1.5 us forecast, +2.6 measured** (u products up to 124.6; 122.0 before [rows 3]). The last mod1 panel came 2.4 us earlier (46.74; 1.5 forecast), but E0, begun at 35.95 as forecast, ended at 54.3, not at 51.8, and past the 54 that the prediction had named as a sign of being wrong. The last five of its instructions ran beside POOL's BB products at 1.0 to 1.1 us instead of 0.69, and the eight xnT instructions behind it took 5.46 us. The prediction let BB touch "E0's last level and the gains" and gave it no price of its own. E10 shows that taking the overhang away doesn't help in the better order; in E4 it left the end of the u products where E3 has it.

**To the key norm: as forecast.** The panels with the table halves ended at 109.6 (110 forecast), the ukv stage took 20.8 us (21.2), uq ended at 154.4 (154.0), the root of q at 157.8 (157.5), the keys were ready at 173.0 (173.1). V by ACT was priced at nothing; E9 shows nothing.

**The chain of panels: as forecast, with terms that partly cancel.** gate6 came at 190.4 (190.8 forecast), mod2[15] at 201.7 (202.6), the first kT copy at 207.6 (208.6). Too high were BP2 (8.4 us, 9.5 forecast, as its instructions took 0.69 to 0.73 us beside the short first levels of E1), gate6 (5.44, 6.0) and the halves of mod2[15] (3.4, 4.1); too low were the load of gate6 (6.4, 5.8) and the sums for gain2 (1.8, 1.1). E7 confirms the mechanism: without the chain the copy comes 22.9 us earlier. gate6 at 5.44 us, not 3.6, and the cold scores also end the rival "shorter chain".

**The kT stage: nearly as forecast.** Twelve CP0 parts of 1.26 to 1.84 us, last copy near 228.8 (228.6): the stage began 1 us earlier and took 1.2 us longer than forecast. E5 shows that the parts' price is POOL's: 0.74 us alone. The rival "free tables" asked for parts below 1.1 us and falls; "full turns" asked for a pace of 1.95 us, copy included, and falls too, as two parts and a copy took 3.3 to 3.6 us, 1.63 to 1.79 a part (1.6 forecast) and 1.5 to 1.6 without the copy. The Trainium skill (SBUF — State Buffer, section "SBUF: two separate sides") has the two engines exclude each other for whole instructions; the trace agrees with it in the doubling (E5's 0.74 against 1.55), but the measured pace stays under the 0.74 + 1.22 us of strict turns, and it is the measured pace that counts here.

**Cold scores: +1.5 us forecast, +4.9 measured. This is the step that failed.** The prediction wrote "for the clock 1.5 us (0 to 2.5)". Attention took 27.2 us against 22.3, outside even its bounds. The size varies: 1.3 to 4.9 us over the cores of the two profiles of the changed kernel, above 2.5 on eleven of sixteen, and 1.8, within the bounds, on the slowest core of the second. The direction was right and the size was not: the clock was 0.50 for the whole kT stage, and sixteen score products took 0.67 us or a little more instead of 0.37, up to 242 us, 13 us into attention: 16 x 0.3 us is nearly the whole of the term. E3 gives it by itself: 4.6 us. The prediction shows no working for its 1.5 us. The one price of a low clock among its rows, a gate panel of 5.24 against 3.62 us [rows 3], is about as large; the score products were not priced at the low clock one by one.

**State-space part: -12.4 us forecast, -12.4 measured, with luck in it.** Block 0 took 13.2 us as forecast, block 1 16.95 (17.6 forecast). But POOL's list ended at 263.5 and not near 259: E1, CP2 and CP3 were done at 249.2 (249), and BP3 took 14.3 us where the prediction gave it 10. W came 3.5 us late as well (263.2 against 259.7, of which the scores' clock is 3.4), so the list had still ended as block 0 began. With the clock as forecast, BP3 would have run some 4 us into block 0; "POOL late" was not tested by that.

**The sum.** +21.6 us up to W, -12.4 in the state-space part, and +9.1 at the end of the span, against +5.7 forecast. The missing 3.4 us are as large as the miss in the clock's term on this core; the other terms cancel to within 1 us. In the second profile the clock cost only 1.8 us on the slowest core, and the time was 462.5 us all the same: there the first kT copy came 1.5 us later, and W only 1.4 us earlier (261.8). So the split of the sum into its terms holds for one core of one execution, and only the total is firm. 461.8 us lies inside the forecast's own range (454 to 463).

## What to carry to other kernels

An engine's idle time is a place, not a sum: VectorE idled 20.7 us ahead of cq while the four panels and the table that it had been given stood on the path behind the key norm, and moving the panels back and the table to the idle GpSimd made 2% slower into 4% faster. Before an elementwise table of VectorE goes beside GpSimd's tables, look at what GpSimd does there: the same part took 0.74 us alone, 0.74 to 1.06 beside small levels and 1.26 to 1.84 beside instructions as large as itself. And price the TensorE work that follows a stage in which TensorE mostly waits at the lower clock, product by product. When a stage gains only because it starts later, the gain isn't in the change: write down when the other engines' work beside it is done, and see what happens to the stage when it starts early.

## What was not expected of the hardware

- The same kernel took 455.4 us on one chip and 439.8 on another (E1 and E7) while the kernel before took 453.6 and 454.1 on these two: on the first, TensorE was granted 0.81 in the midst of dense products, and the kernel before had enough waiting of PE elsewhere, or lost it elsewhere, to show none of it in its time. It had a mean clock of 0.917 to 0.935 there and 0.94 to 0.96 in nearly all runs on the others; no profile of it was taken there, so where it hides it stays open. On that chip alone E1 would have looked no better than the kernel before.
- In the kT stage of E3 the clock came back with four small products added for each head (0.92), of E8 with the stage cut to 7.1 us (0.76, and 1.00 in attention), while E5's, with PE busy 8.92 of 11.60 us, stayed at 0.50 and its attention took 26.9 us on the slowest core (on four of its eight cores it took 22.2).
- Behind the key norm the twelve instructions of BP2 took 0.69 to 0.73 us beside POOL's first levels of E1, hardly more than the 0.69 of the E0 products of their size with POOL still. POOL paid instead: its instructions of 16 and 32 elements took 0.57 to 0.69 us there, and most of them 0.23 to 0.34 in the kernel before.
